# RWKV recurrence in 64x64 matmul tiles, with each group's own work issued ahead of its preparation slots

### What does this kernel compute?

```python
def wkv7(r, decay, k, v, a, b):
    ...
    def step(state, inp):
        rt, wt, kt, vt, at, bt = inp
        sa = jnp.einsum('bhvk,bhk->bhv', state, at)
        state = state * wt[:, :, None, :] + sa[..., None] * bt[:, :, None, :] + vt[..., None] * kt[:, :, None, :]
        return state, jnp.einsum('bhvk,bhk->bhv', state, rt)

    s0 = jnp.zeros((B_, H, N, N), jnp.float32)
    _, ys = lax.scan(step, s0, xs)
```

### Which lines change?

Every product of the loop is made on a 64x64 tile of the array: the state has its two heads on the two halves of the partitions, its decay is applied by VectorE in the eviction (so GpSimd makes no diagonal blocks), transposes become products with a 64x64 identity, and a new `given` adds into the state's PSUM tile the part that doesn't depend on the running state. Scores, tokens and A·V of two windows become one step per group, at k = 0, 1 and 2. The eviction of M moves from VectorE to ScalarE, the outputs are summed on VectorE, and on every engine the loop's own operations of a stage stand ahead of its slots. The diff is cut to the loop; the rest renames waits and buffers.

```diff
@@ -1307,60 +1294,69 @@
                         r_at(O_DVE, f"out0_{m}")
                     low_rank(lora_g[m % 2][0:96], slice(0, 96), T_GK, 6 if m < PAIRS - 1 else 0, 1).then_inc(sem_, one("lg1"))
 
-            def scores(p, w):
+            def scores(p, g):
 
                 i = p % 2
-                if w == 0:
+                if g == 0:
                     r_at(P_POOL, f"rt_{p}")
                     r_at(P_DVE, f"kt_{p}")
                     r_at(P_ACT, f"afirst_{p}")
-                if w % 2:
-                    r_at(L_DVE, f"sc{p}_{w - 1}")
-                elif w >= 2:
-                    r_at(L_DVE, f"mt{p}_{w // 2 - 1}")
-                elif p >= 1:
-                    r_at(L_DVE, f"mt{p - 1}_{NW // 2 - 1}")
-                for h, c in ((0, 0), (1, 1), (0, 1), (1, 0)):
-                    rows = slice(HD * h, HD * h + HD)
-                    nc.tensor.matmul(PS[chunk(c), h, 0:CH], rB[i][rows, win(w)][:, chunk(c)], rAR[i][rows, w, 1, chunk(c)],
-                                     start=True, stop=True)
-                    last = nc.tensor.matmul(PS[chunk(c), h, CH:3 * CH].rearrange("p (a n) -> p a n", a=2),
-                                            proj[rows, T_K + p, win(w)][:, chunk(c)], rAR[i][rows, w, :, chunk(c)],
-                                            start=True, stop=True)
-                last.then_inc(L_PE.sem, L_PE.one(f"sc{p}_{w}"))
-
-            def tokens(p, w):
-
-                i, b = p % 2, w % 2
-                if w == 0:
+                if p or g:
+                    r_at(L_ACT, f"ly{p}_{g - 1}" if g else f"ly{p - 1}_{NW // 2 - 1}")
+                for s in range(2):
+                    w, at = 2 * g + s, 192 * s
+                    for h, c in QUADS:
+                        rows = slice(HD * h, HD * h + HD)
+                        nc.tensor.matmul(PS[chunk(c), h, at:at + CH], rB[i][rows, win(w)][:, chunk(c)],
+                                         rAR[i][rows, w, 1, chunk(c)], start=True, stop=True)
+                    for h, c in QUADS:
+                        rows = slice(HD * h, HD * h + HD)
+                        last = nc.tensor.matmul(PS[chunk(c), h, at + CH:at + 3 * CH].rearrange("p (a n) -> p a n", a=2),
+                                                proj[rows, T_K + p, win(w)][:, chunk(c)], rAR[i][rows, w, :, chunk(c)],
+                                                start=True, stop=True)
+                last.then_inc(L_PE.sem, L_PE.one(f"sc{p}_{g}"))
+
+            def tokens(p, g):
+
+                i = p % 2
+                if g == 0:
                     r_at(P_POOL, f"bh_{p}")
-                r_at(L_DVE, f"sc{p}_{w + 1 - w % 2}")
-                nc.tensor.transpose(PS[:, b, 0:P], rAR[i][:, w, 0, :], ident)
-                nc.tensor.transpose(PS[:, b, P:2 * P], rBh[i][:, win(w)], ident)
-                nc.tensor.transpose(PS[:, b, 2 * P:3 * P], rKh[i][:, win(w)], ident)
-                nc.tensor.matmul(PS[:, b, 3 * P:4 * P], proj[:, T_V + p, win(w)], con[:, C_CV:C_CV + P],
-                                 start=True, stop=True).then_inc(
-                    L_PE.sem, L_PE.one(f"tok{p}_{w}"))
-
...
-            def a_v(p, w):
-                s = w % 2
-                r_at(L_ACT, f"vz{p}_{w}")
+                r_at(L_DVE, f"sc{p}_{g}")
+                for s in range(2):
+                    w, at = 2 * g + s, 256 * s
+                    for h, c in QUADS:
+                        rows = slice(HD * h, HD * h + HD)
+                        nc.tensor.matmul(PS[chunk(c), h, at + 192:at + 256], proj[rows, T_V + p, win(w)][:, chunk(c)],
+                                         con[rows, C_CV + HD * h:C_CV + HD * h + HD], start=True, stop=True)
+                    for k, src in enumerate((rAR[i][:, w, 0, :], rBh[i][:, win(w)], rKh[i][:, win(w)])):
+                        for h, c in QUADS:
+                            rows = slice(HD * h, HD * h + HD)
+                            last = nc.tensor.matmul(PS[chunk(c), h, at + CH * k:at + CH * k + CH],
+                                                    src[rows, chunk(c)], ident[rows, rows], start=True, stop=True)
+                last.then_inc(L_PE.sem, L_PE.one(f"tok{p}_{g}"))
+
+            def a_v(p, g):
+
+                r_at(L_ACT, f"bk{p}_{g}")
                 for h in range(2):
-                    for c in range(2):
-                        last = nc.tensor.matmul(PS[chunk(c), s, HD * h:HD * h + HD], rSC[s][chunk(c), h, 1, :],
-                                                rVZ[s][chunk(c), h, HD:P], start=True, stop=True)
-                last.then_inc(L_PE.sem, L_PE.one(f"akv{p}_{w}"))
+                    for s in range(2):
+                        for c in range(2):
+                            last = nc.tensor.matmul(PS[chunk(c), s, HD * h:HD * h + HD], rSC[s][chunk(c), h, 1, :],
+                                                    rVs[g % 2][chunk(c), s, h, :], start=True, stop=True)
+                last.then_inc(L_PE.sem, L_PE.one(f"akv{p}_{g}"))
 
...
-            def local(p, w):
-
-                s = w % 2
-                r_at(L_ACT, f"pg{p}_{w}")
-                if s and (p or w > 1):
-                    r_at(L_ACT, f"y{p}_{w // 2 - 1}" if w > 1 else f"y{p - 1}_{NW // 2 - 1}")
-                if not s and (p or w):
-                    r_at(L_DVE, f"st{p}_{2 * w - 1}" if w else f"st{p - 1}_{NC - 2}")
-
...
-            def from_r(p, w, h, c):
-
-                rows = slice(HD * h, HD * h + HD)
-                return nc.tensor.matmul(PS[0:HD, 2 + 2 * (w % 2) + c, CH * h:CH * h + CH],
-                                        con[rows, C_SEL + CH * h:C_SEL + CH * h + CH],
-                                        rAR[p % 2][rows, w, 1, chunk(c)], start=False, stop=(h != c))
-
-            def other_r(p, w):
-
-                r_at(L_PE, f"lo{p}_{w}")
-                for h in range(2):
-                    last = from_r(p, w, h, 1 - h)
-                last.then_inc(L_PE.sem, L_PE.one(f"ry{p}_{w}"))
-
...
-            def carry(p, w):
-
-                s = w % 2
-                for h in range(2):
-                    hc = slice(HD * h, HD * h + HD)
-                    to = slice(P * s + HD * h, P * s + HD * h + HD)
-                    def take(c, cols, left, k, start, stop):
-                        return nc.tensor.matmul(PS[cols, c, to], left[chunk(c), h, cols], rBK[s][chunk(c), k, hc],
-                                                start=start, stop=stop)
-
-                    low, high = slice(0, HD), slice(HD, P)
-                    take(0, low, rPG[s], 0, True, True)
-                    take(1, high, rPG[s], 0, True, False)
-                    take(1, low, rPG[s], 0, True, True)
-                    take(0, high, rPG[s], 0, True, False)
-                    take(1, high, rVZ[s], 1, False, True)
-                    last = take(0, high, rVZ[s], 1, False, True)
-                last.then_inc(L_PE.sem, L_PE.one(f"mn{p}_{w}"))
...
+            def quad(out, h, c, left, right, start, stop):
+
+                return nc.tensor.matmul(PS[HD * h:HD * h + HD, out[0], out[1]:out[1] + CH], left, right, start=start, stop=stop)
+
+            def cols(h):
+                return slice(HD * h, HD * h + HD)
+
+            def carry(p, g):
+
+                for s in range(2):
+                    r_at(L_ACT, f"pg{p}_{2 * g + s}")
+                    for h, c in QUADS:
+                        quad((c, CH * s), h, c, rPG[s][chunk(c), h, 0:HD], rBKs[g % 2][chunk(c), s, 0, cols(h)], True, True)
+                    for h, c in QUADS:
+                        quad((c, P + CH * s), h, c, rPG[s][chunk(c), h, HD:P], rSC[s][chunk(c), h, 0, :], True, False)
+                    for h, c in QUADS:
+                        last = quad((c, P + CH * s), h, c, rVs[g % 2][chunk(c), s, h, :], rSC[s][chunk(c), h, 2, :], False, True)
+                last.then_inc(L_PE.sem, L_PE.one(f"mn{p}_{g}"))
+
+            def reads(p, g):
+
+                for s in range(2):
+                    for h, c in QUADS:
+                        last = quad((2 + c, CH * s), h, c, rPG[s][chunk(c), h, 0:HD], rSC[s][chunk(c), h, 0, :], True, True)
+                last.then_inc(L_PE.sem, L_PE.one(f"lr{p}_{g}"))
+
+            def given(p, c):
+
+                n, s = c % 2, c // 2 % 2
+                if c % 4:
+                    r_at(L_PE, f"o{p}_{c - 1}")
+                elif p or c:
+                    r_at(L_DVE, f"y{p}_{c // 4 - 1}" if c else f"y{p - 1}_{NW // 2 - 1}")
+                e = c // 4 % 2
+                for k, right in enumerate((rPG[s][:, :, HD:P], rVs[e][:, s])):
+                    for h in range(2):
+                        last = quad((5 - n, 0), h, n, rBKs[e][chunk(n), s, k, cols(h)], right[chunk(n), h, :], k == 0, False)
+                last.then_inc(L_PE.sem, L_PE.one(f"n{p}_{c}"))
 
             def state(p, c):
-                s = c // 2 % 2
-                r_at(L_DVE, f"mt{p}_{c // 4}")
-                r_at(L_ACT, f"ry{p}_{c // 2}")
```

(190 more changed lines are left out.)

127 lines of the change are left out of this document (45 added, 82 removed).

### What did one profiled run look like?

How to read it: one execution, slowest core, us unless ns; L and a number is a source line. 1 busy time by engine, 2 the same in 40 slices (tenths; PEclk the granted TensorE clock), 3 DMA queues, 4 the chain that set the end, 5 groups by cost and what they waited for, 6 DMA issues and landing times.

```text
span 1718.9 us, 30289 instructions
## 1 busy us (share of the span) xinstructions
PE 1651.7 (96%) x11840; PEld 1275.3 (74%) x11840; DVE 1122.1 (65%) x1728; ACT 869.8 (51%) x1687; POOL 767.1 (45%) x555
## 2 busy tenths in 40 slices
PE   8999999988989888999999999999999999999997
PEld 6676777655666567688977677788888888888886
DVE  8744344336466675633687769887858866784788
ACT  5323333354425444511453467766667566666763
POOL 4210212011211012313493257868768695867771
PEclk9999999998899999999999999999999999999999
DMA  6100010001121223332302003020202212120202
GB/s 242 37 25 22 25 47 1 22 6 37 27 56 28 47 40 112 136 111 73 111 25 74 1 1 98 14 86 26 74 27 72 63 37 92 31 74 25 74 1 98
DMA packets 82841, 94.45 MB, mean 55 GB/s; under 512 B 53776, under 2 KB 56336, under 8 KB 82704
## 3 DMA queue, kind: packets, MB, share of 16 engines
q1 hardware_dynamic: 82704, 92.57, 17.2%
HBM read 82.57 MB, written 9.98 MB: 54 GB/s over the span
## 4 chain that ended last, share of the span: by engine, by line
PE 77%; DVE 12%; ACT 4%; issue 3%; DMA 2%; POOL 2%; SPq 0%; DVEq 0%; ACTq 0%; POOLq 0%
PE PS L1727 39%; PE PS L1054 8%; PE PS L969 5%; PE PS L1155 3%; PE PS L1194 2%; PE PS L1173 2%; PE PS L1683 2%; PE PS L1228 2%; PE PS L1519 1%; PE PS L1661 1%; PE PS L1231 1%; POOL sa L917 1%; DVE H L2915 1%; PE PS L1363 1%; DVE xn L2333 1%
## 5 line engine op out<-in xcount | busy, mean ns | idle before, releaser
L1727 PE MATMUL PS<-memr,wsp 128*128 128x512 f32 x1488 | 357.6, 391 | 1.4 <-DVE memr L2897 1.4
L1727 PEld LDWEIGHTS PS<-memr,wsp 128*128 128x128 f32 x1488 | 278.7, 188 | 63.6 <-DVE memr L2897 3.6
L932 POOL TENSOR_TENSOR wsp<-sa,wsp 128x512 fp32r<-128x512 f32 x120 | 165.9, 1386 | 167.4 <-ACT wsp L2155 167.2
L1727 PE MATMUL PS<-memr,wraw_r 128*128 128x512 f32 x744 | 181.6, 393 | 0.5 <-DVE memr L2897 0.5
L1727 PEld LDWEIGHTS PS<-memr,wraw_r 128*128 128x128 f32 x744 | 140.5, 189 | 31.6 <-DVE memr L2897 1.2
L1727 PE MATMUL PS<-tmp_r,wsp 128*128 128x512 f32 x564 | 147.2, 395 | 2.5 <-DVE tmp_r L2897 2.3
L1054 PE MATMUL PS<-xn,wsp 128*128 128x512 f32 x576 | 146.3, 400 | 2.4 <-DVE proj L2378 1.5
L2897 DVE TENSOR_TENSOR memr<-PS,memr 128x512 fp32r<-128x512 f32 x185 | 126.2, 682 | 33.8 <-ACT PS L2193 33.8
L823 POOL CAST wsp<-wraw 128x1024 fp32r<-128x1024 f32 x24 | 28.2, 1175 | 239.2 <-PE PS L1054 112.5
L2915 DVE TENSOR_TENSOR H<-PS,H 128x512 f32<-128x512 f32 x160 | 108.2, 686 | 40.3 <-PE PS L1727 24.3
L1862 ACT ACTIVATE H<-PS,mst 128x128 f32<-128x128 f32 (+3 forms) x64 | 47.4, 741 | 165.1 <-DVE mst L2462 165.1
(11 more groups left out here) (384 smaller groups left out, 3438.1 us busy)
## 6 DMA issues: line engine op xcount, KB each, us to landing
sa<-in_weights_dram SPq DMA_DIRECT2D x40, 512.0 KB, 4.3
wraw<-in_weights_dram SPq DMA_DIRECT2D x24, 512.0 KB, 3.8
sa<-in_weights_dram SPq DMA_DIRECT2D x48, 256.0 KB, 2.8
H<-in_x_dram SPq DMA_DIRECT2D x16, 512.0 KB, 7.1
sbx<-in_weights_dram SPq DMA_DIRECT2D x32, 256.0 KB, 2.9
H<-in_weights_dram SPq DMA_DIRECT2D x8, 512.0 KB, 6.9
out_dram<-sbx SPq DMA_DIRECT2D x16, 256.0 KB, 2.1
a_dram<-H SPq DMA_DIRECT2D x16, 128.0 KB, 2.5
```

The lines of the kernel that those rows point to most:

```text
L932: nc.gpsimd.tensor_tensor(w[:, 1, :], w_source(g), w[:, 0, :].bitcast(F32), ALU.subtract).then_inc(mw_rest, 1)
L1727: last = nc.tensor.matmul(PS[:, bank_of(g), :], w[:, a, win(k)], x[:, b, :], start=(k == 0 and (a, b) == (0, 0)), stop=(k == ROWS - 1 and ...
```

### How fast was the old version?

| what | before |
|---|---|
| median of runs | 1725.84 us |
| the profiled execution's own time | 1721.01 us |
| its span | 1718.9 us |
| busy over the span: PE, DVE, ACT, POOL | 96%, 65%, 51%, 45% |
| busy from 512 to 710 us: PE | 176.87 of 198.00 us |
| busy from 512 to 710 us: DVE, ACT, POOL | 129.39, 96.23, 40.19 us |
| granted TensorE clock, 512 to 710 us | 0.99 |

### What was expected?

TensorE's chain, stopping for VectorE or ScalarE evictions, was taken to set the recurrence loop's time. Stops gained 13 us, plus 3 us less work, minus 6 us delay: 10 us less, 1716 us from 1725.84, range 1702 to 1731.

### Faster or slower?

The edit cost 2.0% of the run time.

The changed kernel took 1758.32 us (median of 4 runs, 1755.49 to 1760.95), against 1723.79 us of the kernel before beside it: 1.0199 times as long, 95% interval 1.0168 to 1.0231, so some 34 us slower. The profiled execution took 1760.95 us, its span 1759.1 us.

What follows compares the result with a forecast made beforehand.

Steps and rivals of the forecast that it cites:

- TensorE runs a chain that keeps stopping for evictions: Recurrence loop, about 445 to 710 us: TensorE sets the time, its chain stopping for VectorE or ScalarE evictions, 18 us.
- 13 of 18 us of stops are gained: TensorE's loop stops for the sum of M, A·V's token copy and the state copy: 13 of 18 us saved.
- TensorE's work falls by 3 us: TensorE's products in the loop: less work per group, 3 us less over 16 groups.
- state and output products: TensorE in the loop: state products were to fall to half, 0.4 us less per group.
- tokens, counted as even: TensorE's token products in the loop: their work was to stay even.
- the local part with the new products, counted as a little dearer: TensorE, per group: local part from 56 to 32 products, some 0.7 us less; 16 new ones cost about 0.9 us.
- its 30 ns a product: TensorE in the loop: a run of four-tile products was to go at about 30 ns each.
- Order costs 6 us: Head of each group: VectorE waits for the reads where slots used to run, 6 us of delay.
- The strongest way to a slower end: Heads of all 16 groups: VectorE idles some 2 us, becomes the limit; 32 us lost against 16 gained, 1742 us.

### Why the prediction missed

The kernel was forecast at 1716 us, some 10 us faster, and took 1758.32 us, 2.0% slower than before. The main cause is the order: an operation of the loop placed first on VectorE or ScalarE waits there for TensorE, slot work (the next pair's preparation and the last pair's finish) that was ready is held behind it, and TensorE later stands still for what follows. With the 64x64 tiles kept and the order put back the kernel took 1721.83 us, ratio 1.0008 (0.9985 to 1.0030); with the old tiles and a like order alone it took 1796.24 us, ratio 1.0438 (1.0394 to 1.0482).

- *TensorE runs a chain that keeps stopping for evictions.* Right. It stood still for 25.6 of 245.1 us of the loop before, and the change acted on such stops.
- *13 of 18 us of stops are gained, because M leaves by ScalarE and the token copies come earlier.* This step failed. The wait for the sum of M went, and that for A·V fell from 7.0 to 5.3 us, but the time went to other waits: state products waited 13.2 us for the state update instead of 2.5, the solve 7.8 us for the A·V copy instead of 1.3, slots' products 17.4 us instead of 2.0. Standing still rose from 25.6 to 63.1 us. Each wait was counted as if the operation behind it came sooner in real time by coming sooner in the list; it can't start before its producer. Nor is it the order alone: with the new tiles in the old order TensorE still stood still for 46.4 us, as products waited 14.8 us for the read sum (VectorE's addition that completes a group's reads) and the solve 8.9 us for the A·V copy.
- *TensorE's work falls by 3 us.* The direction was right, the size far off. With the old order put back, TensorE was busy for 193.9 us in the loop against 219.5 before, 25.6 us less. By lines of the profile, state and output products fell by 6.5 us, about as counted; tokens, counted as even, by 8.0 us, and the local part with the new products, counted as a little dearer, by 13.0 us. The rows behind its 30 ns a product show 29, 20 and 15 ns for one record, weight loads counted too, so they fix no such pace. The smaller work brought nothing to the end: standing still rose by 20.8 us in that kernel, its largest wait being 14.8 us for VectorE's read sum, and the 4.8 us by which the loop was shorter in the profile don't show in the times. The Trainium skill warns of this on its page "TensorEngine Tiling (Array Packing)", section PSUM Bottleneck: tiling speeds up TensorE but not the emptying of PSUM, which may become the limit. The trace agrees in part: that wait and the two next largest, 8.9 and 5.1 us, are all for PSUM evictions, but the read sum lasts 0.42 us, and waits for it of up to 5.4 us came from its place behind slots.
- *Order costs 6 us, by delays in groups whose slots are VectorE's.* This step failed and decided the sign. The order cost 33 to 37 us: 1758.3 against 1721.8 us by the medians, 0.0191 of 1722 us by the ratios. Two things were left out. First, VectorE's wait at the head of a group (13.6 us before 7 read sums, 1.9 us each) comes back at TensorE's slots: their products waited 17.4 us (for 5.4 of them the profile names no releaser), and 1.9 us with the order put back. That is most of the 16.7 us by which standing still differs. Second, the clock: with equal matmuls, the loop's standing still grew by 16.7 us and its busy time by 20.7 us, at a granted clock of 0.85 against 0.94. The other large stops of the changed kernel are no net cost of its order. State products waited 13.2 us; with the order put back output products waited 14.8 us for the read sum instead. On ScalarE token copies waited 1.9 us, then 3.2 us of slots ran, then the A·V copy, and the solve stood still for 2.2 us; with the order put back the solve waited 8.9 us in all, in shorter pieces. Whether longer stops cost more clock than shorter ones of the same sum is not shown.
- *The strongest way to a slower end: VectorE idles 2 us at the head of each group and becomes the limit, 1742 us.* Its idle time was sized well, and this was the side that came out. But VectorE did not become the limit by its work: it was busy for 161.0 of 277.7 us, and TensorE lost time by what came late. Nor is that head the whole: with VectorE's two slots alone put back the kernel took 1746.58 us, ratio 1.0167 (1.0122 to 1.0212), not clearly less than the changed kernel's 1.0199 (1.0168 to 1.0231); with the order of the chunk steps alone put back it took 1743.33 us, ratio 1.0131 (1.0114 to 1.0147), clearly less; the forecast counted the earlier steps as gain alone. Only with everything put back was the loss gone.

Why a late operation blocks ready ones is told by the Trainium skill, "PSUM — Partial Sum Buffer", section Engine vs sequencer instructions: "ScalarE/VectorE/GpSimdE queues are strict FIFO." The trace agrees: while VectorE waited 1.21 us for the reads at 481 us, four slot operations of 1.2 us each, which needed nothing from TensorE, stood behind, and they ran back to back as soon as the read sum was done.

What stays open: how the last 25 us, beyond the two slots of VectorE, divide between VectorE's and ScalarE's parts, as ScalarE's order alone wasn't tried. Nor was a finer order, with short slots ahead of the read sum and long ones behind it. How much of the order's cost the clock would give back if TensorE never stood still is not settled either: 62 unread products in the longest stops raised the loop's clock from 0.85 to 0.91, and the kernel took 1748.44 us, ratio 1.0174 (1.0135 to 1.0214), which overlaps the changed kernel's.

### What carries over to other kernels?

In an in-order queue, put the critical operation where its input is ready, not as early as it can stand: for each one moved ahead, read from the trace when its producer ends, and count the wait as time taken from everything behind it. Too late costs as well: with the slots first, the read sum came up to 5.4 us late. An engine at 65% can make the busiest one wait, and the loss counts again when TensorE's clock falls. Where a change joins a new form with a new order, time the two apart; here the form alone was worth nothing, and a like order cost 75 us with the old form and 33 to 37 us with the new one.

### What did the runs show of the hardware?

Not expected: how much the clock adds. The granted clock in the loop was 0.97, 0.94, 0.90, 0.90, 0.85 and 0.84 in six kernels that stood still for 25.6, 46.4, 57.9, 53.4, 63.1 and 66.0 us of it (loop length less TensorE's busy time), whichever tile form they had. The kernel with unread products in its stops breaks the row: 0.91 at 36.9 us. A stretch of 5 us with TensorE busy for 1.54 us was followed by one at 0.50, that is 1.2 GHz. With the same matmuls, standing still 16.7 us more came with 20.7 us more busy time, and 40.4 us more with 27.4 us.
